# Value products of an attention layer as three split passes over 256 queries, with two pieces of VectorE's work one step later

### Which function is being tuned?

```python
def c_mixer(x, norm_g, w_in, qn_g, kn_g, w_out):
    h = rms_norm(x, norm_g)
    q, k, v = jnp.split(h @ w_in, [8 * 128, (8 + 2) * 128], axis=-1)
    q = apply_axial_rope(rms_norm(q.reshape(b_, s_, 8, 128), qn_g), ang_row, ang_col)
    k = apply_axial_rope(rms_norm(k.reshape(b_, s_, 2, 128), kn_g), ang_row, ang_col)
    v = v.reshape(b_, s_, 2, 128)
    ...
    def block(qblk):
        sc = jnp.einsum('bqkgd,bskd->bkgqs', qblk, k).astype(jnp.float32) * scale
        pr = jax.nn.softmax(sc, axis=-1).astype(v.dtype)
        return jnp.einsum('bkgqs,bskd->bqkgd', pr, v)
    ...
    return x + o @ w_out
```

### Which lines change?

The values and the transposed weights are split into a high and a low part, and a value product becomes three passes, high by high, high by low and low by high. The prompt's four steps of a head become two items of 256 queries, with the sample's two steps between them, so a head has three items of 256 queries. ScalarE's copy of a transposed weight tile now makes the high part, and VectorE makes the low part one slot later. Value products and their results move one slot later. VectorE's reciprocal of a head's root goes from slot 2 to slot 3 of a unit, and with it VectorE's split of the weights of a projection two units on. The diff, cut to its core:

```diff
-    for _s, _len in ((0, SEQ), (SEQ, DEC)):
-        for _q in range(_len // P):
-            STEPS.append((len(ITEMS), _h, _s, _len, _q))
-        ITEMS.append((_h, _s, _len))
+    for _s, _len, _q in ((0, SEQ, 0), (SEQ, DEC, 0), (0, SEQ, 2)):
+        STEPS += [(len(ITEMS), _h, _s, _len, _q), (len(ITEMS), _h, _s, _len, _q + 1)]
+        ITEMS.append((_h, _s, _len, _s + _q * P))
         LAST_STEP.append(len(STEPS) - 1)
-HEAD_STEPS = len(STEPS) // AH
+HEAD_STEPS, HEAD_ITEMS = len(STEPS) // AH, len(ITEMS) // AH
...
             _put(_at + 11 + _r + LAG, "flip", _t)
+            _put(_at + 12 + _r + LAG, "flip_low", _t)
             if _t in LAST_STEP:
-                _put(_at + 13 + _r + LAG, "values", LAST_STEP.index(_t))
-                _put(_at + 14 + _r + LAG, "result", LAST_STEP.index(_t))
+                _wait = 1 if _t < len(STEPS) - 1 else 0
+                _put(_at + 13 + _wait + _r + LAG, "values", LAST_STEP.index(_t))
+                _put(_at + 14 + _wait + _r + LAG, "result", LAST_STEP.index(_t))
...
+        if _j == AH // KVH - 1:
+            _put(_at + 11 + HEAD_STEPS, "values_high", 1)
+            _put(_at + 13 + HEAD_STEPS, "values_low", 1)
         for _r in range(HEAD_STEPS):
             _put(_at + 11 + _r, "scores", _j * HEAD_STEPS + _r)
         for _r in range(HEAD_STEPS):
             _put(_at + 12 + _r, "softmax", _j * HEAD_STEPS + _r)
     _put(_at + 2, "sums", _i)
+    _put(_at + (3 if _kind == "q" else 2), "scale", _i)
...
+LOW_SLOT = {n: 3 if kind == "q" else 2 for n, (kind, _, _) in enumerate(C_UNITS) if kind in "qo"}
...
-        v_c = at("v_c", [TT, KVH * HD], Dreg + 4 * KB3)
+        v_turned = at("v_turned", [TT, HD], Dreg + 5 * KB3)
+        v_hi = [at("v0_hi", [TT, HD], Dreg + 4 * KB3, F32R), at("v1_hi", [TT, HD], Dreg, F32R)]
+        v_lo = [at("v0_lo", [TT, HD], B + 14 * KB3, F32R), at("v1_lo", [TT, HD], Dreg + KB3, F32R)]
...
-        probsT = [at("probs_t", [4, SEQ], Dreg + 8 * KB3),
-                  at("sample_t", [7, TOK], T_AT[5])[:, 0:7:6, SEQ:TOK]]
+        QW = 2 * P
+        probs_hi = [at("probs_hi", [4, QW], Dreg + 8 * KB3, F32R),
+                    at("sample_hi", [7, TOK], T_AT[5], F32R)[:, 0:7:6, SEQ:TOK]]
+        probs_lo = [at("probs_lo", [4, QW], Dreg + 8 * KB3 + 4 * QW * 4, F32R),
+                    at("sample_lo", [2, QW], sample_lo_at, F32R)]
...
-                    pe.wait_ge(pT_read, j - 1)
+                    pe.wait_ge(pT_lo, j - 1)
...
-                h, s0, ln = ITEMS[a]
-                kv = h // (AH // KVH)
-                pe.wait_ge(pT_read, LAST_STEP[a] + 1)
+                h, s0, ln, _ = ITEMS[a]
+                kv, sample = h // (AH // KVH), int(s0 > 0)
+                pe.wait_ge(v_split, kv + 1)
+                pe.wait_ge(pT_lo, LAST_STEP[a] + 1)
                 if a:
                     pe.wait_ge(pv_lo, a)
                 for m in range(ln // P):
-                    last = pe.matmul(values_bank[:, 0:ln], v_c[:, s0 // P + m, kv * HD:(kv + 1) * HD],
-                                     probsT[a % 2][:, m, 0:ln], start=m == 0, stop=m == ln // P - 1)
+                    last = product3(values_bank[:, 0:QW], v_hi[kv][:, s0 // P + m, :], v_lo[kv][:, s0 // P + m, :],
+                                    probs_hi[sample][:, m, :], probs_lo[sample][:, m, :], m == 0, m == ln // P - 1)
                 last.then_inc(pv_done, 1)
...
-                if a >= 2:
-                    act.wait_ge(pv_done, a - 1)
-                act.activation(probsT[a % 2][:, 0:ln // P, qt * P:(qt + 1) * P],
-                               flip_bank(j)[:, 0:ln].rearrange("p (m q) -> p m q", q=P), ACT.Copy).then_inc(pT_read, 1)
+                earlier = a - (1, 3, 2)[a % HEAD_ITEMS]
+                if earlier >= 0:
+                    act.wait_ge(pv_done, earlier + 1)
+                act.activation(probs_hi[int(ln == DEC)][:, 0:ln // P, qt % 2 * P:(qt % 2 + 1) * P],
+                               flip_bank(j)[:, 0:ln].rearrange("p (m q) -> p m q", q=P), ACT.Copy).then_inc(pT_hi, 1)
+
+            def values_halved():
+
+                act.wait_ge(s_done, AH // KVH * HEAD_STEPS)
+                act.activation(v_hi[1][:, :, :], v_turned[:, :, :], ACT.Copy).then_inc(v_halved, 1)
 
             def result_hi(a):
-                h, s0, ln = ITEMS[a]
+                h, _, _, q0 = ITEMS[a]
                 act.wait_ge(pv_done, a + 1)
-                act.activation(pairB[:, h, 0, s0:s0 + ln], values_bank[:, 0:ln], ACT.Copy).then_inc(pv_hi, 1)
+                act.activation(pairB[:, h, 0, q0:q0 + QW], values_bank[:, 0:QW], ACT.Copy).then_inc(pv_hi, 1)
...
             def result_lo(a):
-                h, s0, ln = ITEMS[a]
+                h, _, _, q0 = ITEMS[a]
                 dve.wait_ge(pv_hi, a + 1)
-                dve.tensor_tensor(pairB[:, h, 1, s0:s0 + ln], values_bank[:, 0:ln],
-                                  pairB[:, h, 0, s0:s0 + ln].bitcast(F32), ALU.subtract).then_inc(pv_lo, 1)
+                dve.tensor_tensor(pairB[:, h, 1, q0:q0 + QW], values_bank[:, 0:QW],
+                                  pairB[:, h, 0, q0:q0 + QW].bitcast(F32), ALU.subtract).then_inc(pv_lo, 1)
+
+            def flipped_lo(j):
+
+                a, _, _, ln, qt = STEPS[j]
+                part, sample = slice(qt % 2 * P, (qt % 2 + 1) * P), int(ln == DEC)
+                dve.wait_ge(pT_hi, j + 1)
+                dve.tensor_tensor(probs_lo[sample][:, 0:ln // P, part], flip_bank(j)[:, 0:ln].rearrange("p (m q) -> p m q", q=P),
+                                  probs_hi[sample][:, 0:ln // P, part].bitcast(F32), ALU.subtract).then_inc(pT_lo, 1)
+
+            def first_values_lo():
+
+                dve.wait_ge(vT_read, HEADS + 1)
+                dve.tensor_tensor(v_lo[0].rearrange("p (a m) e -> p a m e", a=2),
+                                  unit_ps[:, 1, :, 0:HALF].rearrange("p a (m e) -> p a m e", m=HT),
+                                  v_hi[0].rearrange("p (a m) e -> p a m e", a=2).bitcast(F32), ALU.subtract).then_inc(v_split, 1)
+
+            def second_values_lo():
+
+                dve.wait_ge(v_halved, 1)
+                dve.tensor_tensor(v_lo[1][:, :, :], v_turned[:, :, :], v_hi[1][:, :, :].bitcast(F32),
+                                  ALU.subtract).then_inc(v_split, 1)
...
-                    if what == "sums":
+                    if what == "scale":
                         head_inverse(i)
                     elif what == "turn":
                         turned(i)
...
                         normalized(i)
                     elif what == "result":
                         result_lo(i)
-                if slot - PREP_SLOT.get(slot // 8 - 1, 0) in range(8, 8 * len(C_UNITS) + 1, 8):
+                    elif what == "flip_low":
+                        flipped_lo(i)
+                    elif what == "values_turn" and i == 0:
+                        first_values_lo()
+                    elif what == "values_low":
+                        second_values_lo()
+                if slot - LOW_SLOT.get(slot // 8 - 1, 0) in range(8, 8 * len(C_UNITS) + 1, 8):
                     ahead(BASE["c"] + j - 1)
             project("c_out", 1)
             ffn(1, pairB, None)
```

More of the change, by code:

```diff
@@ L303, in trunk_kernel @@
         expsum = at("expsum", [2, 2], fresh(32))
+        sample_lo_at = fresh(2 * 2 * P * 4)
         assert place[0] <= nc.sbuf_usable_end, (place[0], nc.sbuf_usable_end)
@@ L441, in trunk_kernel @@
                                                       sem("s_inv"), sem("s_norm"))
-        pT_done, pT_read, pv_done, pv_hi, pv_lo = (sem("pT_done"), sem("pT_read"), sem("pv_done"), sem("pv_hi"),
-                                                   sem("pv_lo"))
+        pT_done, pT_hi, pT_lo, pv_done, pv_hi, pv_lo = (sem("pT_done"), sem("pT_hi"), sem("pT_lo"), sem("pv_done"),
+                                                        sem("pv_hi"), sem("pv_lo"))
+        v_halved, v_split = sem("v_halved"), sem("v_split")
         input_passed = sem("input_passed")
@@ L1082, in between @@
                             pe.wait_ge(vT_read, HEADS + i)
+                            pe.wait_ge(v_split, i)
                         for m in range(TT):
@@ L1103, in _ @@
                         if kind == "o":
-                            pe.wait_ge(pv_lo, 2 * (k + 1))
+                            pe.wait_ge(pv_lo, HEAD_ITEMS * (k + 1))
                         if j == 0 and k == KT - 1 and half == 0:
@@ L1514, in _ @@
                     elif what == "values_turn":
-                        values_turned(HEADS + i + 1, unit_ps[:, 1, :, 0:HALF], v_c[:, :, i * HD:(i + 1) * HD])
+                        values_turned(HEADS + i + 1, unit_ps[:, 1, :, 0:HALF], (v_turned if i else v_hi[0])[:, :, :])
+                    elif what == "values_high":
+                        values_halved()
                 if slot - PREP_SLOT.get(slot // 8 - 1, 0) in range(8, 8 * len(C_UNITS) + 1, 8):
```

### What did one profiled run look like?

One profiled execution on the slowest core, in us unless ns is written; L12 is line 12 of the kernel. 1 busy time (PEld: TensorE's weight loads), 2 busy tenths in 40 slices (PEclk: granted clock), 3 DMA queues, 4 the chain that ended last, 5 costly groups with the idle time before them and its releaser, 6 DMA issues.

```text
span 1622.6 us, 23698 instructions
## 1 busy us (share of the span) xinstructions
PE 1591.4 (98%) x9384; PEld 1542.8 (95%) x9384; DVE 1039.4 (64%) x1623; ACT 660.2 (41%) x1070; POOL 81.2 (5%) x51
## 2 busy tenths in 40 slices
PE   6999899999999999999999999999999999999998
PEld 5999889999999999999999888799999999999998
DVE  5433665786775577478654666678677747746754
ACT  4533224553343244144342666555424414413431
POOL 3000100000000000000132221000000000000000
PEclk9999999999999999999999999999999999999999
DMA  5122002122222122212223211032232222231232
GB/s 140 53 64 54 27 17 75 53 78 66 66 78 79 53 78 78 80 52 72 73 80 87 60 42 40 12 91 57 61 92 68 71 70 59 65 87 52 77 88 68
DMA packets 197293, 108.11 MB, mean 67 GB/s; under 512 B 5536, under 2 KB 195104, under 8 KB 197184
## 3 DMA queue, kind: packets, MB, share of 16 engines
q1 hardware_dynamic: 195520, 104.61, 22.9%
q0 software_dynamic: 288, 1.57, 0.3%
q10 hardware_dynamic: 1376, 0.42, 0.1%
HBM read 99.51 MB, written 3.15 MB: 63 GB/s over the span
## 4 chain that ended last, share of the span: by engine, by line
PE 86%; DVE 7%; ACT 3%; issue 2%; DMA 1%; ACTq 0%; POOL 0%; DVEq 0%; POOLq 0%
PE unit_ps L584 13%; PE unit_ps L586 13%; PE unit_ps L585 13%; PE unit_ps L885 12%; PE unit_ps L886 12%; PE unit_ps L887 12%; PE unit_ps L1063 2%; DVE h_pair L1790 1%; DVE w_lo L1533 1%; PE misc_ps L1030 1%; PE misc_ps L584 1%; PE misc_ps L586 1%; PE misc_ps L585 1%; PE unit_ps L779 1%; DVE w_lo L1536 1%
## 5 line engine op out<-in xcount | busy, mean ns | idle before, releaser
L885 PE MATMUL unit_ps<-h_pair,w_hi 128*128 128x384 f32 x1232 | 412.7, 335 | 4.1 <-ACT t L1412 3.0
L887 PE MATMUL unit_ps<-h_pair,w_lo 128*128 128x384 f32 x1232 | 411.6, 334 | 0.0
L886 PE MATMUL unit_ps<-h_pair,w_hi 128*128 128x384 f32 x1232 | 411.5, 334 | 0.0
L584 PE MATMUL unit_ps<-pair_b,w_hi 128*128 128x384 f32 x960 | 322.6, 336 | 3.4 <-DVE w_lo L1533 2.1
L586 PE MATMUL unit_ps<-pair_b,w_lo 128*128 128x384 f32 x960 | 320.9, 334 | 0.0
L585 PE MATMUL unit_ps<-pair_b,w_hi 128*128 128x384 f32 x960 | 320.8, 334 | 0.0
L885 PEld LDWEIGHTS unit_ps<-h_pair,w_hi 128*128 128x128 f32 x1232 | 231.2, 188 | 6.1 <-ACT t L1412 3.6
L886 PEld LDWEIGHTS unit_ps<-h_pair,w_hi 128*128 128x128 f32 x1232 | 231.3, 188 | 0.0
L887 PEld LDWEIGHTS unit_ps<-h_pair,w_lo 128*128 128x128 f32 x1232 | 231.2, 188 | 0.0
L584 PEld LDWEIGHTS unit_ps<-pair_b,w_hi 128*128 128x128 f32 x960 | 180.2, 188 | 5.0 <-DVE w_lo L1533 3.0
L585 PEld LDWEIGHTS unit_ps<-pair_b,w_hi 128*128 128x128 f32 x960 | 180.3, 188 | 0.4
(11 more groups left out here) (265 smaller groups left out, 2047.4 us busy)
## 6 DMA issues: line engine op xcount, KB each, us to landing
w_raw<-in_w_gate SPq DMA_DIRECT2D x22, 512.0 KB, 4.0
w_raw<-in_w_up SPq DMA_DIRECT2D x22, 512.0 KB, 5.2
w_raw_more<-in_w_gate SPq DMA_DIRECT2D x22, 512.0 KB, 4.0
w_raw_more<-in_w_up SPq DMA_DIRECT2D x22, 512.0 KB, 5.3
w_raw<-in_w_down SPq DMA_DIRECT2D x24, 384.0 KB, 3.5
w_raw_more<-in_w_down SPq DMA_DIRECT2D x24, 384.0 KB, 3.5
w_raw<-in_ab_w_in SPq DMA_DIRECT2D x16, 512.0 KB, 4.0
w_raw<-in_c_w_in SPq DMA_DIRECT2D x12, 512.0 KB, 3.8
```

What stands on the lines that cost most here:

```text
L584: pe.matmul(out, w_hi, m_hi, start=start, stop=False)
L885: pe.matmul(out, hi, m_hi, start=starts and k == 0, stop=False, skip_group_check=True)
L886: pe.matmul(out, hi, m_lo, start=False, stop=False, skip_group_check=True)
L887: last = pe.matmul(out, lo, m_hi, start=False, stop=k == HK - 1, skip_group_check=True)
```

### What were the times without the change?

| | |
|---|---|
| time, median of 3 | 1628.19 us (1628.08 to 1630.2) |
| profiled execution | 1624.75 us, its span 1622.6 us |
| TensorE busy, whole span | 1591.4 us (98%) |
| VectorE busy, whole span | 1039.4 us (64%) |
| ScalarE busy, whole span | 660.2 us (41%) |
| granted TensorE clock, all slices | 9 tenths or more |
| value products, first and last start | 913.8 and 1051.6 us |
| 945 to 965 us: TensorE, VectorE, ScalarE busy | 20.00, 13.37, 13.62 us |
| 1005 to 1025 us: TensorE, VectorE, ScalarE busy | 19.05, 14.51, 14.09 us |
| 905 to 1060 us: VectorE waits for ScalarE's root of a head | 15.8 us in 6 waits |
| 905 to 1060 us: VectorE waits for TensorE's scores | 16.4 us in 9 waits |

### Did it help?

The kernel now needs 0.97% more time.

The changed kernel took 1644.48 us (median of 5 runs, 1637.77 to 1648.98), against 1628.19 us for the kernel before (5 runs, 1626.35 to 1633.56): a ratio of 1.0097, with a 95% interval of 1.008 to 1.0113. It is about 1% slower. The profiled execution took 1643.15 us, its span 1641.4 us, 18.8 us more than the span before.

What follows compares the result with a forecast made beforehand. TensorE was taken to set the pace in the attention stage. Net losses of about 2 us in each of six heads and 1 us in each of two summed to 14 us slower: 1642 us, range 1626 to 1650.

Steps and rivals of the forecast that it cites:

- The mechanism that it named: Attention stage: the next value product waits for VectorE's sample result, so TensorE stalls some 2.9 us per head.
- the wait: Attention stage, before the next value product: VectorE needs 7.7 us, TensorE about 4.8 us; stall some 2.9 us per head.
- two losses: Attention stage: VectorE's low parts, 3.5 us per head, would alone still fit; no loss from TensorE's clock was named.
- The saving: TensorE's value products: 4.29 us per head become 3.45 us, giving back 0.85 us, some 6.8 us over eight heads.
- The list of operations: VectorE, first scores to sample's low part: maxima, reciprocal, weight split 1.5, evacuation, low part, normalization, rotary, result; 7.7 us.
- The step that failed: VectorE, attention stage: low parts of 3.5 us per head fit; the order, weight split of 1.50 us behind first maximum, does not.
- 20.8 us of waits: Attention stage: stalls of some 2.9 us per head; net losses about 2 us in six heads, about 1 us in two.

### Why was the prediction right?

The prediction held: it gave 1642 us, 14 us slower, and 1644.48 us was measured, 16.3 us slower. The mechanism that it named, TensorE waiting for VectorE before a value product, is the main cause. But one step of its story was wrong, the wait was mis-sized, and two losses were put at nothing, so that the number came out as near as it did partly by luck.

**The main cause: one PSUM bank and one wait.** A head used to have two value products, the prompt's and the sample's, and has three now: two for the prompt's halves of 256 queries, the sample's between them. All go into one bank, and each waits until VectorE has taken the low part of the result before it. Now the third product follows the sample's product closely, and VectorE gets to the sample's result only behind a long list of other work. The wait cost 14.1 us in the profiled execution (0.6 us before the change). With the third product in another bank, and all of VectorE's work kept, the kernel took 1626.2 us instead of 1644.48 us, and that wait was 0.4 us. The other bank removed the slow stretches of the clock too, so the 18 us between the two are the wait and what followed from it. The Trainium skill, page "PSUM — Partial Sum Buffer", section "PSUM bank collisions raise a hardware error", asks that accesses of different engines be ordered by bank (strictly by bank and group of 32 partitions) and not by address; no run here shows what happens otherwise, and the experiment took another bank and left that order in place.

**The saving.** The prediction took 0.85 us per head, 6.8 us over eight heads, for split passes over 256 columns instead of float32 products over 512. With neither the wait nor VectorE's low parts in the way (that pass read the high part again) the kernel took 1620.65 us against 1627.14 us for the kernel before on the same chip, 6.5 us less, and a head took 19.05 instead of 19.76 us, 0.71 us less. Before the change a head's four 512-column value products were eight matmuls, 3.43 us on the chain, 0.86 us for each product, and a split pass over 512 columns takes 0.23 us on the chain. The Trainium skill, page "FP8 and Floating Point Precision", section "TensorE Precision Notes", gives float32 four passes through the array; 0.86 / 0.23 = 3.7 is close to that.

**The wait.** The forecast set VectorE's work between a head's first scores and the low part of the sample's result, 7.7 us, against TensorE's work up to the product that needs this result, 4.8 us, and so had a wait of 2.9 us per head. Measured in one head it was 6.85 us against 4.92 us, and with 0.14 us from the end of the one to the start of the other an idle time of 2.07 us. The list of operations was right, and its sum too large: the weight split took 1.18 us and not 1.50 us, and the operations as listed in the trace, 7.35 us together, overlap by half a microsecond.

**The step that failed.** The prediction held that the added low parts alone would fit, and laid the delay to the order: the weight split and the reciprocal of a head's root, moved behind the first maximum. With both put back where they had been, the kernel took 1651.16 us, longer still, and TensorE waited 17.1 us for value results instead of 14.1 us: VectorE then stood still for 3.00 us until ScalarE had the root, and did the rest of its list later. The split stands so close to the first scores because the value product of the prompt (3.43 us) no longer lies on TensorE between a head's column sums (the matmuls that its root waits for) and those scores. Before, in one head, ScalarE's high part of the weights ended at 934.43 us and the first scores were read at 938.25 us, so 3.8 us were free for the split; after, the high part ended at 962.94 us and the first scores were read at 963.09 us, 0.15 us later. The move was a sensible answer to that, and not the cause. The lines, two before and two after the change (start, us, what; an end is the start and the duration added):

```profile
933.38 1.05 ACT L1152 ACTIVATE w_hi<-w_raw 128x1024 fp32r<-128x1024 f32 x1
938.25 0.69 DVE L2063 TENSOR_REDUCE negmax<-misc_ps 128x1 f32<-128x512 f32 x1 [2.29 <-PE misc_ps L586]
```

```profile
961.89 1.05 ACT L1167 ACTIVATE w_hi<-w_raw 128x1024 fp32r<-128x1024 f32 x1
963.09 0.69 DVE L2086 TENSOR_REDUCE negmax<-misc_ps 128x1 f32<-128x512 f32 x1 [1.62 <-PE misc_ps L599]
```

**What was not foreseen: the clock.** In four stretches after such waits TensorE was granted 1.2 GHz. One head without that (963.09 to 984.47 us, from first maximum to first maximum) took 21.38 us, one with it (940.14 to 963.09 us) 22.95 us. The difference of 1.57 us is close to half of the 4.00 x (1 - 0.57) x 2 = 3.4 us spent at half clock. So the steps of one head are: 19.05 us with neither burden, 19.39 us with VectorE's low parts but the third product in a bank of its own, 21.38 us with the wait (19.39 + 2.07 = 21.46), 22.95 us with the wait and a slower clock. That the clock was a further cost was read from the traces; no run kept the wait's length and held the clock.

**Where luck came in.** The forecast of 14 us slower, with 6.8 us saved, stood on 20.8 us of waits. Measured, the waits grew by 13.5 us (14.1 against 0.6), and less the 6.5 us saved that is only 7 us. The rest lies in two losses that the forecast put at nothing. VectorE's low parts cost 5.55 us: with the third product in another bank, the kernel took 1626.2 us with them and 1620.65 us without. Of the 18.8 us by which the profiled execution grew, that leaves about 6 us, an estimate, for the clock: three heads at 1.57 us and one longer stretch. An oversized wait stood in for both.

**VectorE's load.** Without the low parts of the transposed weights the kernel still took 1634.97 us and TensorE still waited 10.7 us for value results, with VectorE busy for 12.16 us in 20, less than the 13.37 us before the change. With them and the other bank VectorE was busy for 16.41 us in 20 and nothing was lost against before. So the load is ruled out as the main cause. The low parts still cost 19.39 - 19.05 = 0.34 us in a head in the middle of the stage, and 5.55 us over the whole kernel, more than eight times 0.34 us; where the rest of it arises is not shown. That takes up nearly all of the 6.5 us saved, and is why the change with the other bank, at 1626.2 us, is no faster than the kernel before, at 1627.14 us, beyond the noise.

### What carries over to other kernels?

When work is split into more pieces that share one result buffer, count anew what the engine that empties the buffer has to do before each release: here the added piece came about 2 us too early for it in most heads, and the waits (14.1 us) took more than twice what the cheaper matmuls gave back (6.5 us). In this kernel, whose engines work in program order, what counted was the list of operations between the event that VectorE waits for and the release that TensorE needs, not VectorE's busy share: it had idle time elsewhere in the same head. A wait on TensorE can cost more than its length, here 1.57 us more in a head where the clock fell behind it.

### What did the runs show of the hardware that was not expected?

A single idle time of about 2 us in a stream of matmuls was followed by a stretch at 1.2 GHz in some heads (granted clock 0.57 over 948 to 952 us) and not in others (1.00 over 968 to 972 us after an equal 2.07 us). Over the five runs of the changed kernel the mean granted clock ranged from 0.990 to 0.995, and the fastest run, 1637.77 us, was the one at 0.995, the two slowest, 1648.54 and 1648.98 us, those at 0.990 and 0.991. A difference of 0.005 over some 1640 us is about 8 us of the 11 us between fastest and slowest, an estimate: the scatter of this kernel goes largely with its clock.

Split passes over 256 columns ran 0.12 us apart although each needs new weights whose load is recorded with 0.19 us; the loads overlapped, and a pass took about half of the 0.23 us of a pass over 512 columns.

The same weight split of 128x1024 on VectorE took 2.00 us from 857.96 us, ahead of the stage, where GpSimd was at work nearly all the time, 1.50 us before the change, where GpSimd's operation ended 0.41 us after the split began (934.87 and 934.46 us), and 1.18 us after the change, where GpSimd had finished (962.22 us) before the split began (964.05 us). That GpSimd slows it fits these times; no run took GpSimd's work away.
